# Filter-tap squares moved from VectorE to ScalarE and TensorE, and the first signal transposed ahead of the taps' transform, in a two-layer hybrid encoder

## The diff under test

The two squares of the taps run on ScalarE, in place. VectorE adds the two directions' squares (both tap tiles), and then the two tap tiles, so that TensorE has one tile to sum instead of two. `vt0` goes ahead of `kd0` in the job list and on TensorE, and ScalarE copies it ahead of the taps' spectrum. On VectorE the first filter's squares go behind the second filter's last taps and two merges.

```
-HYENA = (jobs_of("mla_o", 0, 1) + jobs_of("kd0", *range(4)) + jobs_of("kn0", 0) + jobs_of("vt0", 0, 1)
+HYENA = (jobs_of("mla_o", 0, 1) + jobs_of("vt0", 0, 1) + jobs_of("kd0", *range(4)) + jobs_of("kn0", 0)
...
+                def squared_taps(o):                      # ScalarE
+
+                    sc.wait_ge(*vec["k_sd"](l, 2 * o + 2))
+                    for z in range(2):
+                        sc.activation(k_fb[o][:, z], k_fb[o][:, z], ACT.Square).then_inc(*act["k_sq"].rise())
...
+                squared_taps(0)
+                signal(0)
                 tap_spectrum(0)
-                signal(0)
+                squared_taps(1)
                 odd_times(0)
                 tap_spectrum(1)
...
                 def squared_taps(o):                      # VectorE
-                    if o:
-                        v.wait_ge(*act["k_root"](l, o))
-                    step(v.tensor_tensor(k_sq, k_fb[o][:, 0], k_fb[o][:, 0], ALU.mult))
-                    link(v.tensor_tensor(spec[:, 0:2], k_fb[o][:, 1], k_fb[o][:, 1], ALU.mult))
-                    result("k_sq", v.tensor_tensor(k_sq, k_sq, spec[:, 0:2], ALU.add))
+                    v.wait_ge(*act["k_sq"](l, 2 * o + 2))
+                    link(v.tensor_tensor(k_sq, k_fb[o][:, 0], k_fb[o][:, 1], ALU.add))
+                    result("k_sq", v.tensor_tensor(k_sq[:, 0], k_sq[:, 0], k_sq[:, 1], ALU.add))
...
                 even_odd_taps(0)
-                squared_taps(0)
                 for name, i in KF_HEADS[HEADS - 1]:
                     decayed(int(name[2]), i)
                 merge(("mla_o", 0), 2, 0)
                 merge(("mla_o", 1), 2, 1)
+                squared_taps(0)
                 tap_spectrum(0)
                 even_odd_taps(1)
                 squared_taps(1)
...
                     for ch in range(WT):                  # TensorE, kn
-                        for t in range(TT):
-                            ins = pe.matmul(b[:, ch:ch + 1], k_sq[:, t, ch * P:(ch + 1) * P], ones[:, 0:1], start=t == 0, stop=t == TT - 1)
+                        ins = pe.matmul(b[:, ch:ch + 1], k_sq[:, 0, ch * P:(ch + 1) * P], ones[:, 0:1], start=True, stop=True)
...
                 mla_out(0)
                 mla_out(1)
+                turn_signal(0)
                 tap_spectrum(0)
-                turn_signal(0)
                 signal_spectrum(0)
```

More of the change, by code:

```diff
@@ L213 @@
 SCALAR = dict(odd=4, turned=2, root=4, u=4, ph=18, kraw=2, pa=6, mid=WT, latent=2,
-              gate=BRANCH * KT, wave=32, size=32, turns=32, qcopy=4, knope=4, v=4, exp=24, probT=12, o=8, filt=2, k_root=2,
+              gate=BRANCH * KT, wave=32, size=32, turns=32, qcopy=4, knope=4, v=4, exp=24, probT=12, o=8, filt=2, k_sq=4, k_root=2,
               k_dft=8, seq=4, gelu=1, glu=4, xa_qk=4, rexp=2, h_tok=4, back=QUADS, hg=2 * QUADS,
@@ L219 @@
               spec=8, z=4, x=12, sel=1, pick=TT * QUADS, flag=1, rmax=1, r12=1, wpick=TT * QUADS, hid=QUADS, yrow=QUADS)
-VECTOR_STEPS = 388
+VECTOR_STEPS = 386
 READY = dict(s5_exp=2, s5_sin=2, s5_col=1, s5_bT=4, s5_cT=4, s5_arg=2, s5_rows=1, s5_b=1, s5_c=1, s5_turned=9)
```

## The computation

```
def hyena_filters(seqlen, ...):
    ...
    fwd, bwd = filt[:, :, 0], filt[:, :, 1]            # 256 taps x 2 orders x 512 channels each
    k = jnp.concatenate([fwd, jnp.zeros_like(fwd[:1]), bwd[:0:-1]], axis=0)
    k = k * lax.rsqrt(jnp.sum(k * k, axis=0, keepdims=True) + EPS)
    return jnp.fft.rfft(k, axis=0)

def mixer_hyena(p_h, ...):
    v, x1, x2 = jnp.split(short_conv(p_h, conv_w), 3, axis=-1)
    k_f = hyena_filters(...)
    z = x1 * fft_conv(v, k_f[:, 0], bias[0])
    z = x2 * fft_conv(z, k_f[:, 1], bias[1])
    return z @ w_out
```

## Where the time went without the edit

| what | value |
| --- | --- |
| median of 3 runs | 1483.23 us (1483.04 to 1484.87) |
| profiled execution's own time | 1481.7 us |
| its span | 1479.7 us |
| TensorE matmul busy | 1337.8 us, 90% |
| VectorE busy | 750.4 us, 51% |
| ScalarE busy | 468.3 us, 32% |
| chain that ended last | PE 69%, DMA 20%, DVE 7%, ACT 2% |
| granted TensorE clock, 347 to 356 us (layer 0, `kn0` to `vd0`) | 0.81 |
| granted TensorE clock, 356 to 372 us | 1.00 |
| granted TensorE clock, 1057 to 1110 us (layer 1) | 1.00 |

### Its profile

The page is one execution under the profiler, slowest core; times in us unless marked ns, Lnnn a source line. Parts: engine busy times, 40 slices in busy tenths (PEclk is TensorE's granted clock), DMA queues, the critical chain, the costliest instruction groups (busy, mean ns, idle before and its releaser), DMA issues.

```text
span 1479.7 us, 21495 instructions
## 1 busy us (share of the span) xinstructions
PE 1337.8 (90%) x8923; PEld 1042.7 (70%) x8923; DVE 750.4 (51%) x1455; ACT 468.3 (32%) x940; POOL 34.5 (2%) x57
## 2 busy tenths in 40 slices
PE   7999999999999996777699999999999999876677
PEld 6778888866888863444478888888678898543345
DVE  6887987668832330200239868774896224010002
ACT  3633577353101320210044336762620022110002
POOL 7000000000000000000010000000000000000000
PEclk9999999999999998899899999999999999988789
DMA  9754555432276399999955454444204836999984
GB/s 238 189 134 132 181 140 143 106 129 86 83 258 222 143 383 419 421 419 419 379 184 171 113 151 120 138 136 149 93 29 161 336 115 280 408 418 419 421 351 191
DMA packets 168617, 333.26 MB, mean 225 GB/s; under 512 B 39081, under 2 KB 125687, under 8 KB 145730
## 3 DMA queue, kind: packets, MB, share of 16 engines
q1 hardware_dynamic: 165794, 326.65, 61.6%
q0 software_dynamic: 2144, 4.59, 1.3%
q10 hardware_dynamic: 576, 0.57, 0.1%
HBM read 328.76 MB, written 4.06 MB: 225 GB/s over the span
## 4 chain that ended last, share of the span: by engine, by line
PE 69%; DMA 20%; DVE 7%; ACT 2%; issue 1%; SPq 1%; DVEq 0%; ACTq 0%
PE psum L1749 44%; DMA wide<-in_moe_w_up 19%; PE psum L2180 7%; PE psum L1816 2%; PE psum L2114 2%; PE psum L2013 2%; PE psum L1976 1%; PE psum L1839 1%; PE psum L1803 1%; PE psum L2170 1%; PE psum L2209 1%; PE psum L2202 1%; PE psum L2045 1%; PE psum L1850 1%; DVE arena L1332 1%
## 5 line engine op out<-in xcount | busy, mean ns | idle before, releaser
L1749 PE MATMUL psum<-hT,ring 128*128 128x256 f32 x2464 | 542.2, 380 | 1.3 <-DVE hT L1206 1.3
L1749 PEld LDWEIGHTS psum<-hT,ring 128*128 128x128 f32 x2464 | 463.4, 189 | 76.6 <-issue 13.3
L2180 PE MATMUL psum<-wide,arena 128*32 128x256 f32 x1024 | 82.7, 494 | 99.2 <-DMA wide<-in_moe_w_up 99.2
L1640 DVE TENSOR_TENSOR arena<-arena,psum 128x256 f32<-128x256 f32 x16 | 9.8, 610 | 255.6 <-PE psum L2180 255.6
L2180 PEld LDWEIGHTS psum<-wide,arena 128*32 128x32 f32 x1024 | 39.2, 141 | 141.1 <-DMA wide<-in_moe_w_up 104.0
L1749 PE MATMUL psum<-wide,ring 128*128 128x256 f32 x512 | 113.2, 380 | 0.0
L725 ACT ACTIVATE arena<-psum 128x512 f32<-128x512 f32 (+2 forms) x76 | 41.2, 553 | 212.8 <-PE psum L1749 165.5
L1749 PEld LDWEIGHTS psum<-wide,ring 128*128 128x128 f32 x512 | 96.5, 190 | 14.2 <-issue 1.6
L998 ACT ACTIVATE arena<-psum 128x512 f32<-128x512 f32 x32 | 19.1, 597 | 264.2 <-PE psum L2170 264.2
L1332 DVE TENSOR_TENSOR_SCAN arena<-s_col,arena 128x256 f32<-128x256 f32 x128 | 81.1, 675 | 0.1
L1661 DVE COPY rope_t<-psum 128x512 f32<-128x512 f32 x16 | 11.1, 692 | 116.5 <-PE psum L2202 116.5
(11 more groups left out here) (388 smaller groups left out, 1982.0 us busy)
## 6 DMA issues: line engine op xcount, KB each, us to landing
ring<-in_w_in SPq DMA_DIRECT2D x64, 1024.0 KB, 5.8
wide<-in_moe_w_up SPq DMA_DIRECT2D x14, 4096.0 KB, 23.9
ring<-in_moe_w_down SPq DMA_DIRECT2D x48, 1024.0 KB, 18.2
gates<-in_moe_w_gate SPq DMA_DIRECT2D x32, 1024.0 KB, 19.5
ring<-in_s_w_glu SPq DMA_DIRECT2D x8, 1024.0 KB, 5.1
ring<-in_w_mix_out SPq DMA_DIRECT2D x8, 1024.0 KB, 5.0
ring<-in_xa_w_kv SPq DMA_DIRECT2D x8, 1024.0 KB, 7.0
memT<-in_moe_w_down SPq DMA_DIRECT2D x8, 1024.0 KB, 18.3
```

Source lines behind the costliest of these rows:

```text
L1749: ins = pe.matmul(out, w[:, k, c0:c0 + m], rhs[:, k, :], start=k == 0, stop=k == nk - 1)
L2180: ins = pe.matmul(psum[rows, b, 0:FF], hg[:, k, rows], weights(e, k), start=k == 0, stop=k == KT - 1)
```

## On the chip

Slower: a run takes 0.53% more time than it did.

The changed kernel takes 1491.17 us (median of 5 runs, 1488.5 to 1493.6) against 1483.04 us before (5 runs, 1482.0 to 1484.87): ratio 1.0053, 95% interval 1.0043 to 1.0064. That is 8.1 us slower, where 2.9 us slower was forecast.

What follows compares the result with a forecast made beforehand. TensorE was taken to bound the kernel almost everywhere, VectorE at the Hyena branch's first inverse transform. VectorE's lateness added 2.1 us over both layers and a lower clock 0.6, giving 1485.9 us, range 1481.5 to 1489.5.

Steps and rivals of the forecast that it cites:

- the savings on TensorE: Ahead of the Hyena branch's first inverse transform: near 3 us a layer saved, all becoming longer wait unless VectorE comes earlier.
- some 5 us: Forecast length of TensorE's pause ahead of the Hyena branch's first inverse transform.
- VectorE is 1.5 us late: VectorE's chain to the first inverse transform: 1.5 us later, costing 1.5 us in layer 1, 0.6 in layer 0.
- The second term: Second filter's squares: three VectorE operations, 3.7 us, become two ScalarE passes and two sums, 4.0 to 4.1 us.
- The first: Transposes run ahead of the taps' transform, so the copy that lets VectorE start comes 1.1 us later.
- the price of the pause: Lower granted clock behind TensorE's pause at the inverse transform: could add 1 to 2 us a layer; 0.6 put in.
- The 0.81: Granted clock that the forecast quoted behind the short wait in layer 0 of the old kernel.
- 0.9 of slack in layer 0: VectorE's spare time before layer 0's first inverse transform, forecast as about 1 us, leaving a loss of 0.6 us.
- 2.1: Forecast loss from VectorE's lateness at the first inverse transforms: 1.5 us in layer 1 plus 0.6 in layer 0.

## Looking back

### Why the forecast had the direction and missed the size

**The main cause.** The change starves TensorE at one point of each layer. VectorE releases the Hyena branch's first inverse transform 1.96 us later (it starts 35.89 us after the start of the latent attention's output product, against 33.93 in layer 1 before), while TensorE gets there sooner, by 2.7 us in layer 1 and 4.4 in layer 0. It then stands idle for 5.3 us, and the transform behind the pause starts at half the clock (0.50 granted) and stays there for most of its length: 6.70 and 6.12 us instead of 3.73 and 3.81. With useless products put into that pause, everything else unchanged, the transform took 3.81 us in both layers at the full clock, and the kernel 1486.22 us instead of 1491.17. Each against the kernel before on its own chip, that is 3.6 us slower instead of 8.1. So 4.6 of the 8.1 us are the half clock behind the pause (4.7 by the length of the two Hyena stages), and the other 3 to 3.5 are VectorE's later release. Of its 1.96 us, 1.5 come from copies on ScalarE that wait for VectorE's late sums of the squares, and 0.4 from the second filter's squares on ScalarE.

**That the savings on TensorE are worth nothing by themselves: right.** The norm's products fell from 1.84 to 0.95 us and the wait for the copied signal vanished; all of it turned into a longer pause, since VectorE is the later of the two there. In layer 0 TensorE saved 1.7 us more than the forecast counted, because the signal's transform no longer ran at half clock (3.68 us instead of 5.35), and that bought nothing either. A pause of "some 5 us" was forecast and 5.32 and 5.33 us were seen.

**That VectorE is 1.5 us late: too little, and one of its causes was missing.** It was 1.96. The forecast's sum was 1.1 us for the transposes ahead of the taps' transform and 0.4 for squares on ScalarE. The second term held: from the end of the tap differences to the next spectrum it is 4.1 us instead of 3.7. The first was 0.95 with the transposes moved alone. But VectorE's start was 1.5 us late, because of a hazard that the forecast didn't look for: ScalarE copies the taps' transform over the squared taps, so the copies wait for VectorE's sums of them, and the change put these sums behind two merges. With squares on ScalarE and the transposes in their old place, the start was 1.5 us late all the same; with the sums moved ahead of the merges as well, the delay was gone and the kernel took 1484.59 us instead of 1487.84. The two delays overlap and don't add: in the full change the same move gave back 0.58 us of start and 1488.78 us.

**The step that failed: the price of the pause.** The forecast said that a lower clock "could add 1 to 2 us in a layer", and put in 0.6 us for both. It was 2.97 and 2.31 us, 5.3 in all, in the transform's own duration. The 0.6 treats the lower clock as an unlikely extra, after one short wait in the old trace (0.69 us idle ahead of the signal's transform at 350.23 us) that had it in one layer and not in the other. The 0.81 that the forecast quotes for that place hides the size: it is the mean of 347 to 356 us, and from 350.20 to 353.40 us the old trace has 0.50. A pause of 5 us slowed the transform in both layers. Corrected in these two places, 1.96 twice less 0.9 of slack in layer 0 plus 5.3, the sum is 8.3 us, and 8.1 was measured.

**How it could have been read.** The old trace had the means. Its 0.69 us wait alone had cost 1.65 us (5.35 instead of 3.70) at a granted 0.50. And the inverse transform lasts 3.7 us, so at half rate throughout it would cost 3.7 more. That is the bound of the term per layer, 7.4 for both; an allowance of 5 us, two thirds of it, would have given 1483.2 + 2.1 + 5 = 1490.3 us.

The Trainium skill, page "TensorE: Matmul & The Clock Gate", section "Part 1: The HAM clock gate", says that the array's clock is gated by the engine's own recent activity, with a half rate after idleness as the default and the full rate released by work. The traces agree: 0.50 when the transform starts after 5.3 us without a product, 1.00 throughout with the pause filled.

**What stays open.** After waits of 0.7 us and of 2.1 to 2.5 us the clock fell in some layers and not in others (5.44 and 3.81 us for the same transform in one execution), and no run here says what decides. With the squares moved alone and with the transposes moved alone the medians are 5.2 and 4.5 us above the kernel before, but the Hyena stages of their profiled executions only 3.3 and 2.6 us longer; the other 1.9 us of each has no cause here. Nor have the 2.3 us that the profiled execution of the change lost in the mixture of experts.

### What to carry to other kernels

Where TensorE's next job waits for another engine, work taken off TensorE ahead of it only lengthens the pause, and the pause can cost more than the work was worth: here 5.3 us of idle time were followed by products that took 2.3 and 3.0 us longer. Before moving work between engines, name the engine that releases the next join and follow its chain through, hazards on reused buffers included: a copy into a buffer that still holds operands waits for their last reader, wherever that reader stands in its program. When two delays lead to one start, take the later, not the sum; and bound a pause's price by what follows it at half rate, read from rows of the old trace.

### What the runs showed of the hardware

- Ahead of the inverse transform, pauses of 4.7 to 5.3 us were followed by slowed products 4 times in 4 (the transform took 5.4 to 6.7 us), waits of 0.58 to 0.68 us 0 times in 4 (3.81 us); between them, pauses of 2.1 and of 2.5 us each went both ways, slowed in layer 0 (5.44 us both times) and not in layer 1 (3.81 us).
- Ahead of the first signal's transform, which follows the norm's one-column products and the transposes, a wait of 0.69 us in the kernel before was followed by a granted 0.50 in layer 0 (5.35 us) and by 1.00 in layer 1 (3.70 us). With the sums early, a wait of 1.41 us was followed by 3.70 us in both layers; with the squares moved alone, one of 2.49 us by 5.16 and 6.21 us. So the length of the wait alone doesn't settle it.
- Filling the changed kernel's pause with 11 useless products of 128x256 (4.91 us) kept the clock at 1.00, and the time was 1486.22 us instead of 1491.17.
- A shorter norm bought next to nothing for the signal behind it where its copies stand after ScalarE's table load: with the squares on ScalarE, the sums early and the transposes in their old place, the norm took 0.95 us instead of 1.84, TensorE waited 1.41 us for the copies instead of 0.69, and the signal's transform started 0.2 us sooner. The load takes 1.28 us, as the Trainium skill, page "ScalarE: Activation LUTs", section "What ACT_TABLE_LOAD costs", has it (about 1283 ns). The page adds about 1380 ns of drain for a switch of sets; in the run with the squares on ScalarE and the transposes in their old place, ScalarE's copies end at 348.72 us, the load runs from 348.75 and the root starts at 350.04, so the measurement shows none.
